# Writing the attention bias tables to memory straight from a 4-partition tile, in place of a copy of 18 KB and a read of that copy

## The chip, the cores and the metric

The kernel runs on one core of a Trainium2 chip. The metric is the device time of one execution, in microseconds (us). Engines are TensorE (PE), VectorE (DVE), ScalarE (ACT), GpSimd (POOL) and SyncE (SP); SP and POOL also issue the DMA transfers here. A "partition" is one of the 128 rows of the on-chip memory.

## The reference, cut to what matters

One layer, 512 tokens of width 1024: a mixer, then a mixture of 16 experts. The mixer projects the tokens with `w_in`, and part of the projection feeds 12 attention heads in three groups, whose scores get a bias from a small learned table, by the distance of query and key:

```python
bias = jnp.moveaxis(rel_bias[t5_bucket(dist * r)], -1, 0)      # rel_bias: 32 buckets x 12 heads
s = jnp.einsum('bnqchd,bnkchd->bnchqk', qb, kb).astype(jnp.float32) * (dh ** -0.5)
s = s + bias.astype(jnp.float32)
s = jnp.where(valid[None, :, None, None], s, -jnp.inf)
...
p = jnp.exp(s - m)
```

The other part goes through a gated depthwise convolution of 31 taps. Both branches are gated, summed and projected by `w_o`; a router then picks two experts for each token.

## The kernel before, in words

**The weight stream.** Weights come in chunks of 1 MB. SP issues the loads into three buffers (`raw_m`, line 370); the load of chunk n waits until DVE has finished with chunk n-3 (`lo_ready`). ACT rounds each chunk to a high part (`hi_m`, line 837) and DVE forms the rest (`lo_m`, line 1049); PE multiplies with both parts (lines 519 to 521). The mixer's PE work is written out as 58 steps; in the first 42 steps each chunk serves two steps. ACT and DVE follow the same step numbers in their own programs, and cut chunk n+1 in the first step of chunk n.

**The bias tables.** At step 2, PE multiplies a constant one-hot table (`btab`) by `rel_bias`, once for each of the three groups (line 592). ACT copies each result to `gsb` (line 923), a tile of 4 partitions (one for each head of a group), 3 groups and 384 floats. To give each query its own shifted view of that row, the row is laid down 128 times in DRAM: POOL first writes `gsb` to `grow` in DRAM (18 KB, line 443), waits for it, and then issues three DMAs, one for each group, that read each row of `grow` 128 times and write `gtab` (12 x 128 x 384 floats, lines 446 and 447). It waits for all three, and then issues six DMAs that read `gtab` with a row pitch of 383 floats, so that each partition gets the row shifted by one element, into `bm` and `bm12` (lines 450 and 454). POOL next waits for the end of the mixer.

**The use of the tables.** Attention is cut into 12 units (`UNIT_STEP`: the first four at steps 14 to 17). For unit u, PE computes the scores (line 544, `scores`), DVE adds the bias out of `bm` (line 1103, `add_bias`) and takes the maximum (line 1105), ACT takes the exponentials (line 885), DVE divides by the sum (lines 1112 and 1116, `normalise`), PE transposes (line 556) and multiplies by the values (line 571). The first `add_bias` waits for all six table loads (`bm_in`). `scores(u)` waits on PE until `add_bias(u-1)` is done, and `transpose_probs(u-1)`, which follows it on PE, until `normalise(u-1)` is done. On DVE the convolution's taps (line 1081) and the cut of the next chunk stand behind `add_bias` in program order.

Of the kernel before, what the change touches and what calls it, by code (L numbers as in the profile page):

```python
# [16 lines left out]
F32 = mybir.dt.float32  # L17
# [6 lines left out]
P = 128  # L24
# [5 lines left out]
NG = 3  # L30
DIL = (1, 4, 16)
HPG = 4
# [13 lines left out]
GTW = 384  # L46
# [79 lines left out]
def build(nc, x, w_in, w_attn_out, w_conv_out, w_o, conv_w, conv_b, conv_ln_g, conv_ln_b,  # L126
# [3 lines left out]
    with ctx:  # L130
# [3 lines left out]
        def at(name, shape, dt, kb):  # L134
            return nc.alloc_sbuf_tensor_at(name, shape, dt, offset=base + int(kb * KB)).ap()

        def sem(name):
            return ctx.enter_context(nc.semaphore(name))
# [28 lines left out]
        gsb = at("gsb", [HPG, NG, GTW], F32, 181.5)  # L167
# [77 lines left out]

        ps = ctx.enter_context(nc.psum_tensor("ps", [P, 8, S], F32)).ap()

        grow = nc.dram_tensor("grow", [HPG, NG, GTW], F32).ap()
        gtab = nc.dram_tensor("gtab", [NG * HPG, P, GTW], F32).ap()
        x1d = nc.dram_tensor("x1d", [S, D], F32).ap()  # L250
        yd = nc.dram_tensor("yd", [2 * S, D], F32).ap()
# [8 lines left out]
        relb_one, pad_zero = sem("relb_one"), sem("pad_zero")  # L260
        cw_T, cw_ready = sem("cw_T"), sem("cw_ready")
        xT_done, xh_ready, xl_ready = sem("xT_done"), sem("xh_ready"), sem("xl_ready")
        gt_mm, gt_sb, grow_out, gt_out, bm_in = (sem(n) for n in ("gt_mm", "gt_sb", "grow_out", "gt_out", "bm_in"))
        proj_done, proj_evac = sem("proj_done"), sem("proj_evac")
        glu_sig, glu_done = sem("glu_sig"), sem("glu_done")
        conv_op = sem("conv_op")
# [157 lines left out]
        def _(pool):  # L424
# [15 lines left out]


            pool.wait_ge(gt_sb, NG)
            pool.dma_start(grow, gsb).then_inc(grow_out, 16)
            pool.wait_ge(grow_out, 16)
            for g in range(NG):
                pool.dma_start(bass.AP(gtab.tensor, g * HPG * P * GTW, [[GTW, P], [P * GTW, HPG], [1, GTW]]),
                               bass.AP(grow.tensor, g * GTW, [[0, P], [NG * GTW, HPG], [1, GTW]])).then_inc(gt_out, 16)
            pool.wait_ge(gt_out, 16 * NG)
            for a in range(2):
                pool.dma_start(bm[:, a], bass.AP(gtab.tensor, a * P * GTW + P - 1,  # L450
# [1062 lines left out]
```

## Time and profile before

| | |
|---|---|
| median of 3 executions | 1124.11 us (1122.8 to 1124.87) |
| the profiled execution, own time | 1122.8 us |
| its span in the trace | 1120.9 us |
| PE, DVE, ACT, POOL busy | 91%, 77%, 55%, 9% |
| mixer until the last mixer chunk | roughly the first 380 us |

The span is the stretch between the first and the last instruction in the trace; the execution's own time is 1.9 us longer. PE is busy in nearly all of the span. So the thing to look for in this kernel is where PE stops: a change to a side engine or to a transfer matters when it makes PE, or the chain of ACT and DVE work that feeds PE, wait.

### The profile page before, as it was taken

How to read it: one execution, taken by the hardware profiler on the slowest of the kernel's cores; microseconds unless marked ns; L12 is line 12 of the kernel's file. 1: busy time of each engine (PE TensorE's matmuls, PEld its weight loads, DVE VectorE, ACT ScalarE, POOL GpSimd, SP SyncE). 2: the span in 40 equal slices, each digit the busy share in tenths (PEclk: the TensorE clock that was granted, in tenths of full speed). 3: DMA queues.
4: the chain of work that ended last, by engine and by line, in shares of the span. 5: the costliest groups of instructions: out<-in, count | busy, mean ns of one | idle time of the engine just before them, and what ended most of it. 6: DMA issues, size and time to landing. Idle time of an engine off the chain costs nothing.

```text
span 1120.9 us, 13480 instructions
## 1 busy us (share of the span) xinstructions
PE 1022.3 (91%) x4834; PEld 849.8 (76%) x4834; DVE 859.4 (77%) x928; ACT 617.7 (55%) x531; POOL 97.7 (9%) x79
## 2 busy tenths in 40 slices
PE   4999999999999993889999999999999999999730
PEld 3788797977868783678888888888888888888630
DVE  3388837374846586779989999899998999999738
ACT  3223415253453323457777777777777777777622
POOL 2110000000000031100111101111011110111014
PEclk8999999999989995789999999999999999999965
DMA  9542212122233645479999999999999999999141
GB/s 287 160 144 76 75 38 75 38 76 76 75 113 105 239 177 225 168 275 366 359 373 348 369 384 357 370 355 371 387 363 361 355 372 388 374 361 343 39 175 75
DMA packets 72192, 270.96 MB, mean 242 GB/s; under 512 B 7444, under 2 KB 28952, under 8 KB 54240
## 3 DMA queue, kind: packets, MB, share of 16 engines
q1 hardware_dynamic: 64352, 252.72, 60.1%
q0 software_dynamic: 7808, 17.80, 4.6%
q8 instruction: 21, 0.34, 0.1%
q14 instruction: 11, 0.09, 0.0%
HBM read 267.12 MB, written 15.48 MB: 252 GB/s over the span
## 4 chain that ended last, share of the span: by engine, by line
PE 84%; DVE 8%; DMA 3%; ACT 3%; issue 2%; SPq 0%; DVEq 0%; POOLq 0%; ACTq 0%
PE ps L771 34%; PE ps L795 17%; PE ps L519 9%; PE ps L520 8%; PE ps L521 8%; PE ps L756 1%; PE ps L746 1%; DMA raw_m<-in_w_in 1%; PE ps L806 1%; DVE ot L1217 1%; PE ps L544 1%; DVE stats L1229 1%; PE ps L627 1%; PE ps L571 1%; ACT hi_m L837 1%
## 5 line engine op out<-in xcount | busy, mean ns | idle before, releaser
L1247 DVE TENSOR_TENSOR lo_m<-raw_e,hi_m 128x2048 fp32r<-128x2048 f32 x102 | 233.5, 2290 | 24.4 <-ACT hi_m L968 22.6
L968 ACT ACTIVATE hi_m<-raw_e 128x2048 fp32r<-128x2048 f32 x102 | 195.5, 1919 | 73.5 <-PE ps L771 48.9
L1247 DVE TENSOR_TENSOR lo_e<-raw_e,hi_e 128x2048 fp32r<-128x2048 f32 x51 | 117.1, 2296 | 15.1 <-ACT hi_e L968 13.3
L519 PE MATMUL ps<-xh,hi_m 128*128 128x512 f32 x288 | 116.5, 405 | 10.2 <-DVE lo_m L1049 10.2
L968 ACT ACTIVATE hi_e<-raw_e 128x2048 fp32r<-128x2048 f32 x51 | 97.9, 1919 | 35.1 <-PE ps L795 18.4
L1049 DVE TENSOR_TENSOR lo_m<-raw_m,hi_m 128x2048 fp32r<-128x2048 f32 x28 | 64.1, 2291 | 66.2 <-ACT hi_m L837 66.1
L520 PE MATMUL ps<-xl,hi_m 128*128 128x512 f32 x288 | 114.3, 397 | 0.0
L521 PE MATMUL ps<-xh,lo_m 128*128 128x512 f32 x288 | 114.0, 396 | 0.0
L771 PE MATMUL ps<-hi_m,xeh 128*128 128x512 f32 x344 | 95.0, 399 | 2.4 <-DVE xel L1389 2.4
L771 PE MATMUL ps<-hi_m,xel 128*128 128x512 f32 x344 | 93.1, 393 | 0.0
L771 PE MATMUL ps<-lo_m,xeh 128*128 128x512 f32 x344 | 93.0, 393 | 0.0
L968 ACT ACTIVATE hi_m<-raw_m 128x2048 fp32r<-128x2048 f32 x34 | 65.3, 1920 | 40.6 <-PE ps L771 40.6
L1247 DVE TENSOR_TENSOR lo_m<-raw_m,hi_m 128x2048 fp32r<-128x2048 f32 x34 | 77.8, 2287 | 9.3 <-ACT hi_m L968 9.1
L1081 DVE SCALAR_TENSOR_TENSOR cacc<-hg,cwt,cacc 128x512 f32<-128x512 f32 x120 | 82.2, 746 | 0.0
L771 PEld LDWEIGHTS ps<-hi_m,xel 128*128 128x128 f32 x344 | 65.2, 190 | 13.9
L771 PEld LDWEIGHTS ps<-lo_m,xeh 128*128 128x128 f32 x344 | 65.2, 190 | 13.9
L771 PEld LDWEIGHTS ps<-hi_m,xeh 128*128 128x128 f32 x344 | 63.8, 190 | 15.2 <-DVE xel L1389 2.8
L519 PEld LDWEIGHTS ps<-xh,hi_m 128*128 128x128 f32 x288 | 55.4, 192 | 25.6 <-DVE lo_m L1049 10.4
L837 ACT ACTIVATE hi_m<-raw_m 128x2048 fp32r<-128x2048 f32 x28 | 53.5, 1910 | 35.0 <-PE ps L521 30.9
L483 POOL DMA_INDIRECT yd<-ye,sidx x17 | 19.2, 1127 | 529.3 <-DVE sidx L1385 483.5
L521 PEld LDWEIGHTS ps<-xh,lo_m 128*128 128x128 f32 x288 | 55.3, 192 | 12.0
L795 PE MATMUL ps<-hi_m,heh 128*128 128x512 f32 x200 | 63.9, 400 | 0.0
(256 smaller groups left out, 1913.1 us busy)
## 6 DMA issues: line engine op xcount, KB each, us to landing
raw_e<-in_expert_w_gate_up SPq DMA_DIRECT2D x85, 1024.0 KB, 6.8
raw_e<-in_expert_w_down SPq DMA_DIRECT2D x68, 1024.0 KB, 7.0
raw_m<-in_expert_w_gate_up SPq DMA_DIRECT2D x51, 1024.0 KB, 7.5
raw_m<-in_w_in SPq DMA_DIRECT2D x21, 1024.0 KB, 5.3
raw_m<-in_w_o SPq DMA_DIRECT2D x4, 1024.0 KB, 4.9
yt<-yd SPq DMA_DIRECT2D x4, 1024.0 KB, 8.0
gtab<-grow POOLq DMA_DIRECT2D x3, 768.0 KB, 8.6
xt<-in_x SPq DMA_DIRECT2D x4, 512.0 KB, 5.5
```

Of the source, the lines that this page charges most:

```text
L483: pool.indirect_dma_start(yd, bass.IndirectOffsetOnAxis(sidx[:, 0:1], 0), ye, None, bounds_check=2 * S - 1, oob_is_err=False).then_inc(y_o ...
L519: pe.matmul(dst, a, c, start=first, stop=False)
L520: pe.matmul(dst, a, d, start=False, stop=False)
L521: return pe.matmul(dst, b, c, start=False, stop=last)
L544: mm = pe.matmul(ps[:, 2 + a, m * w:(m + 1) * w], tokens(q, g, i), keys, start=True, stop=True)
L771: mm = pe.matmul(ps[:, k], rows[:, c], cols[:, k * 512:(k + 1) * 512], start=(c == 0 and n == 0), stop=(c == GU - 1 and n == 2))
L795: mm = pe.matmul(ps[:, 4 + half], rows[:, 2 * c + k], cols[:, k * D + half * 512:k * D + (half + 1) * 512], start=(c + k + n == 0), stop=( ...
L837: act.activation(hi_m[n % HM], raw_m[n % RM], ACT.Copy).then_inc(hi_ready, 1)
L968: act.activation(hi_e[q % HE], raw_e[q % RE], ACT.Copy).then_inc(hi_ready, 1)
L1049: dve.tensor_tensor(lo_m[n % HM], raw_m[n % RM], hi_m[n % HM].bitcast(F32), ALU.subtract).then_inc(lo_ready, 1)
L1081: dve.scalar_tensor_tensor(cacc[:, j], src, w, cacc[:, j], ALU.mult, ALU.add).then_inc(conv_op, 1)
L1247: dve.tensor_tensor(lo_e[q % HE], raw_e[q % RE], hi_e[q % HE].bitcast(F32), ALU.subtract).then_inc(lo_ready, 1)
```

## The change

The copy of `gsb` to DRAM and the wait for it are taken out, and `grow` with them. The three DMAs that write `gtab` now read the on-chip tile `gsb` itself, each of its four rows 128 times. Their number, the bytes that they write (768 KB each), their queue (POOL) and their destination stay; the order of the loops over the destination is now head, row, column, where it was row, head, column. Everything after them is the same.

```diff
-        grow = nc.dram_tensor("grow", [HPG, NG, GTW], F32).ap()
...
-        gt_mm, gt_sb, grow_out, gt_out, bm_in = (sem(n) for n in ("gt_mm", "gt_sb", "grow_out", "gt_out", "bm_in"))
+        gt_mm, gt_sb, gt_out, bm_in = sem("gt_mm"), sem("gt_sb"), sem("gt_out"), sem("bm_in")
...
             pool.wait_ge(gt_sb, NG)
-            pool.dma_start(grow, gsb).then_inc(grow_out, 16)
-            pool.wait_ge(grow_out, 16)
             for g in range(NG):
-                pool.dma_start(bass.AP(gtab.tensor, g * HPG * P * GTW, [[GTW, P], [P * GTW, HPG], [1, GTW]]),
-                               bass.AP(grow.tensor, g * GTW, [[0, P], [NG * GTW, HPG], [1, GTW]])).then_inc(gt_out, 16)
+                pool.dma_start(gtab[g * HPG:(g + 1) * HPG], bass.AP(gsb.tensor, gsb[:, g].offset,
+                               [list(gsb.ap[0]), [0, P], [1, GTW]])).then_inc(gt_out, 16)
             pool.wait_ge(gt_out, 16 * NG)
```

## Rows read from the trace of the kernel before

**Rows 1.** The page, parts 2 and 4: PE by slices of 28 us, and the ending chain.
```profile
PE   4999999999999993889999999999999999999730
...
PE 84%; DVE 8%; DMA 3%; ACT 3%; issue 2%; SPq 0%; DVEq 0%; POOLq 0%; ACTq 0%
```

**Rows 2.** Timeline of POOL, 38 to 60 us: start, duration, operation, [idle before <-releaser].
```profile
38.62 0.53 POOL L443 DMA_DIRECT2D grow<-gsb  x1 [29.36 <-ACT gsb L923]
41.05 2.26 POOL L446 DMA_DIRECT2D gtab<-grow  x3 [1.91 <-DMA grow<-gsb]
54.89 0.71 POOL L450 DMA_DIRECT2D bm<-gtab  x1 [11.57 <-DMA gtab<-grow]
...
57.72 1.41 POOL L454 DMA_DIRECT2D bm<-gtab  x2
```

**Rows 3.** DMA issues, 0 to 220 us: count, KB each, median us from issue to landing.
```profile
gtab<-grow POOLq DMA_DIRECT2D x3, 768.0 KB, 8.6
...
bm<-gtab POOLq DMA_DIRECT2D x4, 128.0 KB, 4.6
...
grow<-gsb POOLq DMA_DIRECT2D x1, 18.0 KB, 2.2
```

**Rows 4.** Timeline of DVE, around the first use of the tables.
```profile
97.12 6.05 DVE L1081 SCALAR_TENSOR_TENSOR cacc<-hg,cwt,cacc 128x512 f32<-128x512 f32 x9
104.66 0.69 DVE L1103 TENSOR_TENSOR sc<-ps,bm 128x512 f32<-128x512 f32 x1 [1.49 <-PE ps L544]
...
108.00 0.69 DVE L1116 TENSOR_TENSOR sc<-sc,rden 128x512 f32<-128x512 f32 x1
```

**Rows 5.** Timeline of PE, 98 to 118 us, attention's rows alone.
```profile
103.88 0.72 PE L544 MATMUL ps<-qk 64*128 64x128 f32 x8
...
110.20 1.14 PE L544 MATMUL ps<-qk 64*128 64x256 f32 x8
111.27 0.66 PE L556 MATMUL ps<-ident,sc 128*128 128x128 f32 x4
```

**Rows 6.** Windows: width, busy PE PEld DVE ACT POOL (x count), clock, DMA share, GB/s.
```profile
49.00:50.00 1.00, 1.00 (x6) 0.84 (x5) 0.41 (x1) 1.00 (x2) 0.00 (x0) 1.00 1.07 426
```

**Rows 7.** Chain of waits, 95 to 145 us: start, us, what.
```profile
104.66 0.70 DVE sc L1103
...
107.76 1.81 ACT hi_m L837
109.60 2.29 DVE lo_m L1049
...
134.80 1.23 DVE sc L1116
```

**Rows 8.** Windows around PE's first idle stretch, same columns as rows 6.
```profile
22.00:27.00 5.00, 5.00 (x12) 3.94 (x13) 3.78 (x4) 0.72 (x1) 0.00 (x0) 0.50 0.68 219
27.00:35.00 8.00, 8.00 (x36) 6.61 (x36) 0.00 (x0) 0.00 (x0) 0.00 (x0) 1.00 0.42 131
```

**Rows 9.** Waits of PE, 20 to 400 us: us in total, times, longest.
```profile
PE ps L519 <- DVE lo_m L1049: 10.2, 1, 10.2
...
PE ps L556 <- DVE sc L1116: 1.0, 2, 0.8
```

**Rows 10.** Weight chunk loads issued in 30 to 42.5 us, then in 60 to 80 us.
```profile
L370 SPq DMA_DIRECT2D raw_m<-in_w_in x1: 368/368/368, 42.5 to 42.5; - x1
...
DMA to landing us min/median/max: 14.1/14.1/14.1
...
L370 SPq DMA_DIRECT2D raw_m<-in_w_in x2: 368/368/368, 64.2 to 76.3; - x2
...
DMA to landing us min/median/max: 5.2/5.2/5.3
```

**Rows 11.** Timeline of ACT: its cuts of chunks 5 to 8.
```profile
71.21 1.91 ACT L837 ACTIVATE hi_m<-raw_m 128x2048 fp32r<-128x2048 f32 x1
...
82.09 1.91 ACT L837 ACTIVATE hi_m<-raw_m 128x2048 fp32r<-128x2048 f32 x1
...
92.97 1.91 ACT L837 ACTIVATE hi_m<-raw_m 128x2048 fp32r<-128x2048 f32 x1
...
107.66 1.90 ACT L837 ACTIVATE hi_m<-raw_m 128x2048 fp32r<-128x2048 f32 x1
```

## The prediction

> **What bounds the kernel now.** I read the page first. PE is at 9 tenths in nearly every slice, and the chain that ended last is 84% PE [rows 1]: time is gained or lost where PE starts or stops waiting. Then POOL's timeline, for the part that is edited. `grow` is issued at 38.62 us, the three `gtab` DMAs from 41.05, and they are waited for until 54.89; the last two table loads go out at 57.72 [rows 2] and take 4.6 us to land [rows 3]. Their second is issued 0.7 later, so the tables are on chip at 57.72 + 0.7 + 4.6 = 63.0 us. Then who needs them: DVE's first bias addition starts at 104.66, and the wait in front of it (1.49 us) ended on PE's scores, not on a transfer [rows 4]. So the table chain has 104.7 - 63.0 = 41.7 us to spare. Last, PE's waits between 20 and 400 us: one of 10.2 us for the first weight chunk, and very small ones; none on the tables [rows 9].
>
> **What is removed.** One DMA of 18 KB and its wait: the `gtab` issues move from 41.05 to 38.62, 2.4 us earlier [rows 2]. Worth nothing by itself, since it lies in front of 41.7 us of slack. The weight chunk that shares the DMA engines with the `gtab` traffic took 14.1 us to land where an undisturbed one takes 5.2 [rows 10]; it was issued at 42.5, so it was there at 56.6, and ACT did not cut it before 71.21 [rows 11]. Hence easing that contention gains nothing either. I see no place where this edit can make PE faster.
>
> **What is changed: who serves the reads.** Before, 3 x 768 KB = 2.36 MB are read from and written to DRAM, with the loop over 128 rows outermost. After, the same 2.36 MB are read out of four partitions, with the loop over four heads outermost. The trace of before has only one transfer out of these four partitions: `grow`, 18 KB in 2.2 us, or 8 GB/s [rows 3]. Nearly all of that is surely start and completion, so it is a far upper bound: 2.36 MB at 8.4 GB/s would be 281 us. The lower bound is the present rate, all three in 54.89 - 41.05 = 13.8 us [rows 2, 3]. Between the two I choose a mechanism. All 16 engines together, writing or reading all partitions, moved 426 GB/s in their best microsecond [rows 6], 26.6 GB/s for one sixteenth. Four partitions are 1/32 of the memory. If access to on-chip memory is divided over partitions as the traffic is over engines, the four rows cannot be read faster than one such share, whichever engines ask: 2.36 MB / 26.6 GB/s = 88.7 us. That is the value I take. It is nearer the middle of the bounds than either end, and it decides everything: the tables are late only if the three DMAs take longer than about 57 us (below), which is a rate under 41 GB/s.
>
> The rows do not prove this share. The Trainium skill speaks against the change here: SBUF — State Buffer, section "Door 1: The DMA port swizzle", says that the partition number decides which of 16 ports a DMA goes through, that partitions 0 to 3 all sit on one, and that 27.6 GB/s was measured there; an estimate by that page is 86 us for the 2.36 MB, where the present rate of the trace would make it 14. No row of this trace has a large transfer from so few partitions, so the trace neither agrees nor disagrees.
>
> **The sum.** The first `gtab` DMA is issued at 38.6. Traffic starts about 1.6 us behind an issue (an estimate: the whole of the 18 KB one took 2.2), so it ends at 38.6 + 1.6 + 88.7 = 128.9. The six table loads need what they need now, from 54.9 to 63.0, 8.1 us, plus some 0.6 for the semaphore to be seen: 137.6 us. DVE adds the first bias at 137.6 in place of 104.66: 32.9 us later. Behind that instruction on DVE stand the first maximum, two taps, `normalise` and the cut of chunk 8; ACT waits for the maximum before its own cut. PE runs step 14 to its end and then waits at the scores of unit 1, now at 110.20, and at the transposes of unit 0, now at 111.27, which want `normalise`, done at 108.7 [rows 4, 5]. PE's own slack is thus 2.6 us, but it is not kept: from 104.66 to about 136 the chain that sets the pace runs through DVE and ACT (bias, exponentials, cut, next bias) and not through PE [rows 7], so all of it shifts by the full 32.9 us and PE with it. Nothing later gives it back, because PE is full from there on. Then the clock: after PE's idle stretch of 10.2 us [rows 9] the granted clock was 0.50, and 12 matmuls took 5.00 us, where 36 took 8.00 at 1.00 [rows 8], so 12 x (0.417 - 0.222) = 2.3 us lost. A stall of 29 us would do the same; half of it should hide, since PE is not the pace-maker in those microseconds. I take 1.2 (0 to 2.3). Sum: 32.9 + 1.2 = 34.1 us.
>
> The profiled execution's own time is 1122.8, which gives 1156.9; it is 1.3 under the median of 1124.1, so against medians I predict 1158. Its own range is 1146 to 1172: the low end is a share half again as fast at the end or less start-up, the high end the rival that follows.
>
> **Rivals.**
> *Weight chunks starve too (slower still).* Chunk loads use the same DMA engines. If an engine that waits for slow reads of `gsb` holds up the chunk's packets, then the load issued at 42.5 does not land in time for 71.21 nor the one issued at 53.7 for 82.09 [rows 10, 11]. Even now the chunk took 14.1 us and landed only after the 13.8 us of `gtab` traffic had ended, so it got no better than an equal turn. In the worst form chunk 6 lands only after 128.9, say at 132; its cuts (1.9 + 2.3 us) and steps 12 and 13 (11 us) put the scores of unit 0 at about 148 instead of 103.9 [rows 5]: 44 us plus up to 2.3, so 1168 to 1170. In a mild form the chunks are 5 to 15 us late, and that hides under the late tables. Chance 0.22 for a cost over 40 us.
> *Not slower: the reads are spread well enough.* The price is decided by one number, the rate out of the four partitions. With four heads outermost, each DMA may get four engines instead of 16. At one sixteenth of 426 GB/s each, that is 106 GB/s: 22 us if all three share the same four, under 8 each if not. The tables then land at 38.6 + 1.6 + 22 + 8.7 = 71 us, 34 us early, and the time stays at 1124. It decides from 41 GB/s up: 38.6 + 1.6 + 57 + 8.7 = 105.9, which is 104.7 and about a microsecond of PE slack. For it speaks that on-chip memory answers faster than DRAM; against it, that the trace shows no such rate out of a few partitions. Chance 0.26.
> The Trainium skill has the rule behind the first half of this rival: DMA: Bandwidth & Descriptors, section "Why a DMA increments its semaphore by 16 and not by 1", says that the slowest dimension of both patterns sets how many engines are used, which here would be 4 and was 16. No row shows engine counts.
> *The edit gains.* Only if a shorter burst of DRAM reads speeds up a chunk that PE waits for; no wait of PE on a chunk exists there after the first [rows 9]. Chance 0.02.
> *Far slower.* Reads in single file, towards the 8 GB/s of `grow`: at 16 GB/s the tables would land at 196 us, 1124 + 91 = 1215. Chance 0.05.
>
> **How the numbers follow.** Late tables as summed 0.45, starved chunks 0.22, hidden 0.26, gain 0.02, far slower 0.05. Predicted is the likeliest, 1158. What this kernel's measurement can tell from no change is about 0.2%, 2.2 us. Faster 0.02; within it 0.25; slower 0.73 (a part of the hidden case is a table that comes a few us late). As the hidden case holds a quarter, the range has to reach it: 1122 to 1172 leaves out some 0.1. Given that it is slower at all, 1146 to 1172.
>
> **What the profile after would show.** POOL's wait for `gtab` grows from 11.6 us to about 88, ending near 129; the windows between 45 and 128 show the DMA engines busy at a low GB/s; DVE's L1103 starts near 138 with a wait of some 30 us that ends on a DMA; PE stands still from about 110 to 142, then a few microseconds with clock 0.50; after 145 every row is the same, shifted by 33 to 35. If chunks starve, ACT's cuts at 71 and 82 wait for DMA, and PE stops ahead of 104. It would be wrong if `bm` loads are issued before 97 us: then four partitions give over 41 GB/s. It would also be wrong if a later stage had slack I have not seen and gave part of the 33 us back.

## The result and the profile after

The changed kernel takes 1181.47 us (median of 4, 1180.31 to 1185.01), where the kernel before takes 1123.45 (median of 4 beside it). The ratio is 1.0526, with a 95% interval of 1.0506 to 1.0547: 58 us slower. The forecast was 1158, in a range of 1122 to 1172. The direction was right; the loss was 58 us and not 34, and the time lies outside the range.

The page of the changed kernel, its span, PE and the granted clock by slices of 29.5 us. Where the kernel before had a 9 for PE in each of these slices [rows 1], the third to fifth now read 7, 0 and 3:
```profile
span 1180.4 us, 13479 instructions
...
PE   4970399999999999568999999999999999999840
...
PEclk8995699999999899668999999999999999999965
```

POOL's timeline of the changed kernel answers to [rows 2]. The three table writes are issued at 39.33, and POOL waits 91 us for them instead of 11.6:
```profile
39.33 3.30 POOL L443 DMA_DIRECT2D gtab<-gsb  x3 [30.05 <-ACT gsb L920]
133.65 0.77 POOL L447 DMA_DIRECT2D bm<-gtab  x1 [91.02 <-DMA gtab<-gsb]
...
136.59 1.44 POOL L451 DMA_DIRECT2D bm<-gtab  x2
```

That is close to what the sum said (88.7 us of transfer, ending at 128.9). But the stop of PE is elsewhere. Timeline of ACT, then of DVE, of the changed kernel; line 834 is the cut of a weight chunk (837 before), line 1100 the bias addition (1103 before), so they answer to [rows 11] and [rows 4]:
```profile
132.80 1.91 ACT L834 ACTIVATE hi_m<-raw_m 128x2048 fp32r<-128x2048 f32 x1 [60.78 <-DMA raw_m<-in_w_in]
```
```profile
163.22 0.69 DVE L1100 TENSOR_TENSOR sc<-ps,bm 128x512 f32<-128x512 f32 x1
```

ACT stood 60.8 us in front of chunk 5, the one that it cut at 71.21 before. And the bias addition has no wait at all in front of it: it comes 58.6 us later than before, but the tables, on chip at 136.59 + 0.7 + 4.2 = 141.5, had then been there for 22 us. DVE never waited for the tables. The chunk loads and PE's waits of the changed kernel (loads issued in 30 to 50 us; then PE's waits from 20 to 440 us) answer to [rows 10] and [rows 9]:
```profile
L369 SPq DMA_DIRECT2D raw_m<-in_w_in x1: 368/368/368, 43.2 to 43.2; - x1
...
DMA to landing us min/median/max: 89.6/89.6/89.6
```
```profile
PE ps L516 <- DVE lo_m L1046: 64.5, 2, 54.8
```

The load of chunk 5 was issued at 43.2 and landed at 132.8, 0.9 us before POOL saw the end of the table writes. Chunks 6 and 7, issued at 54.4 and 64.9, took 81.2 and 73.6 us and landed right behind. PE, which had chunk 4 and what came before, stopped at 82.3 and went on at 137.1: the longest of the two waits above (the other, 9.7 us, is the one for the first chunk, which [rows 9] has too). PE's timeline around the stop, and the chain of waits over it:
```profile
81.88 0.39 PE L518 MATMUL ps<-xh,lo_m 128*128 128x512 f32 x1
137.09 0.79 PE L516 MATMUL ps<-xh,hi_m 128*128 128x512 f32 x1 [54.83 <-DVE lo_m L1046]
```
```profile
71.45 61.33 another core or an unknown queue
...
132.80 1.92 ACT hi_m L834
...
134.74 2.29 DVE lo_m L1046
137.04 7.95 DVE cacc L1078 x12
```
The chain puts the stretch of 61.33 us down to an unknown queue; the row of ACT above names what it waited for, a weight load. Behind it the chain runs through the cuts and the convolution's taps on DVE, and comes to the bias addition without touching POOL.

Windows of the changed kernel (columns as in [rows 6]): during the slow reads some twelve of the 16 DMA engines count as busy, later eight (shares of 0.73 and 0.50), and together they move 32 and 33 GB/s, hardly more than one sixteenth of the 426 GB/s of their best microsecond before [rows 6]. The last row is the restart at the low clock level (1.2 GHz, granted 0.50):
```profile
90.00:100.00 10.00, 0.00 (x0) 0.00 (x0) 0.00 (x0) 0.00 (x0) 0.00 (x0) 0.50 0.73 32
...
110.00:120.00 10.00, 0.00 (x0) 0.00 (x0) 0.00 (x0) 0.00 (x0) 0.00 (x0) 0.50 0.50 33
...
135.00:140.00 5.00, 2.91 (x7) 2.33 (x8) 5.00 (x6) 2.57 (x3) 3.03 (x5) 0.50 0.96 297
```

The account of the 59.5 us of span: 54.8 PE's stop. About 0.7 was there before the change acts: ACT's three copies to `gsb` already start 0.7 later in this execution. About 1.9 for the clock: ACT evacuates step 10 at 144.48 instead of 87.04, 57.4 later, and 57.4 - 54.8 - 0.7 = 1.9. Then 1.1 because DVE, which owed the convolution's taps, came to the first bias addition behind PE instead of ahead of it (no wait where [rows 4] has 1.49). With that the first bias addition is 58.6 us later. The remaining 0.9 comes behind it and was not traced.

### The profile page after: what moved, and what is told of

The parts are those of the page before. It is cut to its first block, busy times and chain, and to the rows that moved or that the text cites. A ratio compares the mean times of both kernels' runs of the same rounds, so it can differ in the third digit from the quotient of the medians.

```text
span 1180.4 us, 13479 instructions
## 1 busy us (share of the span) xinstructions
PE 1025.2 (87%) x4834; PEld 852.0 (72%) x4834; DVE 859.4 (73%) x928; ACT 617.7 (52%) x531; POOL 98.1 (8%) x78
## 4 chain that ended last, share of the span: by engine, by line
PE 79%; DVE 9%; another core or an unknown queue 5%; DMA 3%; ACT 2%; issue 1%; SPq 0%; DVEq 0%; POOLq 0%; ACTq 0%
PE ps L768 32%; PE ps L792 16%; PE ps L516 8%; PE ps L517 7%; PE ps L518 7%; DVE cacc L1078 2%; PE ps L753 1%; DMA raw_m<-in_w_in 1%; PE ps L743 1%; PE ps L803 1%; DVE lo_m L1046 1%; PE ps L541 1%; DVE ot L1214 1%; PE ps L568 1%
## 5 line engine op out<-in xcount | busy, mean ns | idle before, releaser
L516 PE MATMUL ps<-xh,hi_m 128*128 128x512 f32 x288 | 117.8, 409 | 64.5 <-DVE lo_m L1046 64.5
L517 PEld LDWEIGHTS ps<-xl,hi_m 128*128 128x128 f32 x288 | 56.0, 195 | 11.1
```

The source lines that it names most:

```text
L516: pe.matmul(dst, a, c, start=first, stop=False)
L517: pe.matmul(dst, a, d, start=False, stop=False)
```

## The experiments

Most kernels here ran once. Unless said otherwise they are compared with the span of the kernel before, 1120.9 us, or with its median in all runs beside the first set, 1123.0 (17 executions, 1120.68 to 1125.37). Beside the later sets the kernel before ran once each: 1118.99 us beside the slow reads with punctual tables, the late tables and the dose, 1124.11 beside the doubled reads, ScalarE's queue and the 16 rows, 1122.11 beside the long pieces. A difference of up to about 5 us between two single executions is therefore not read.

**Is it the loop order, or the place of the source?** The copy in DRAM is kept, and only the order of the loops is that of the change.
```diff
-  pool.dma_start(bass.AP(gtab.tensor, g * HPG * P * GTW, [[GTW, P], [P * GTW, HPG], [1, GTW]]),
-                 bass.AP(grow.tensor, g * GTW, [[0, P], [NG * GTW, HPG], [1, GTW]]))
+  pool.dma_start(gtab[g * HPG:(g + 1) * HPG],
+                 bass.AP(grow.tensor, g * GTW, [[NG * GTW, HPG], [0, P], [1, GTW]]))
```


> The copy of 18 KB to DRAM stays as in the kernel before; only the loop order of the three table writes is that of the change (head, row, column; before: row, head, column). Theory A (the four source partitions are read through one share of the on-chip memory's paths, 26 GB/s): the source is DRAM here, so the wait for the three writes is under 30 us instead of 91, the tables land by 80 us, and the time is within 3 us of before. Theory B (four outermost rows mean few DMA engines, and these few are slow with pieces of 1536 B, whatever the source): the wait is about 90 us again, chunk 5 lands about 90 us after its issue, and the time is near 1181 us.

Measured 1123.06 us. POOL's wait is 16.6 us:
```profile
61.48 0.76 POOL L450 DMA_DIRECT2D bm<-gtab  x1 [16.61 <-DMA gtab<-grow]
```
The loop order costs 6 us more of transfer than the order before (19.9 us from first issue to end instead of 13.8), and no time that can be seen. It is the source that makes it slow.

**Does the number of shares set the rate?** Four source rows as in the change, but 4 or 32 partitions apart. `relw` is `rel_bias` with each head's column repeated, so that the multiplication leaves each head's row in 4 or 32 partitions of `gsb`.
```diff
-  pe.matmul(ps[0:HPG, 5 + g, 0:GTW], relb[:, HPG * g:HPG * (g + 1)], btab[:, g], ...)
+  pe.matmul(ps[0:16, 5 + g, 0:GTW], relw[:, 16 * g:16 * (g + 1)], btab[:, g], ...)      # 128 in the second kernel
...
-  [list(gsb.ap[0]), [0, P], [1, GTW]]
+  [[4 * gsb.ap[0][0], HPG], [0, P], [1, GTW]]                                             # 32 * in the second kernel
```


> Reads come from the on-chip tile as in the change, still four source rows, head outermost, same bytes; but the four rows lie in partitions 0, 4, 8 and 12 instead of 0, 1, 2 and 3 (the small multiplication writes each head's row four times). Theory A (one share of the paths for four neighbouring partitions, other shares for partitions four apart; the Trainium skill, SBUF — State Buffer, section on the DMA port swizzle, has this rule): four shares, so 2.36 MB at 4 x 26 GB/s is 23 us and the time is within 3 us of before. Theory B (four source rows or four engines are slow as such): 90 us and about 1181 us.

> As the run with rows four apart, but the four source rows lie in partitions 0, 32, 64 and 96. By the page's table of ports these are two shares, not four: an estimate of 45 us for the three writes, tables on chip at about 94 us, chunk 5 late by a few us: 1124 to 1135 us. If distance between partitions alone mattered, as for the rows four apart: 23 us and 1124. If four source rows are slow as such: 90 us and 1181.

A third kernel reads 16 neighbouring rows, each 32 times, and a fourth all 128 rows, each 4 times:
```diff
+  pool.dma_start(bass.AP(gtab.tensor, g * HPG * P * GTW, [[32 * GTW, 16], [GTW, 32], [1, GTW]]),
+                 bass.AP(gsb.tensor, gsb[:, g].offset, [list(gsb.ap[0]), [0, 32], [1, GTW]]))
...
+  pool.dma_start(bass.AP(gtab.tensor, g * HPG * P * GTW, [[4 * GTW, P], [GTW, 4], [1, GTW]]),
+                 bass.AP(gsb.tensor, gsb[:, g].offset, [list(gsb.ap[0]), [0, 4], [1, GTW]]))
```


> The source rows stand in 16 neighbouring partitions (each head's row four times), each read 32 times; 16 outermost rows, so up to 16 engines instead of 12, and by the share theory the same four shares as the run with rows 0, 4, 8 and 12. If the shares set the rate: 22 to 28 us for the three writes as there (27.7 us of wait), within 3 us of before. If the number of source rows or of engines sets it: 16 instead of 4 rows would make it 8 to 10 us.

> Each head's row stands in 32 partitions (128 in all) and each partition is read four times; no copy to DRAM. Same 2.36 MB. Theory A and B both expect an undisturbed transfer: three writes in 8 to 14 us, tables on chip at 56 to 62 us. The table chain then has 43 us or more to spare, so the time is that of before within 0.2% (1121 to 1126 us). If taking the copy out gained something by itself, it would show here as more than 2 us faster.

The end of POOL's wait, one row of each kernel's timeline, in the order rows 4 apart, rows 32 apart, 16 rows, 128 rows:
```profile
68.58 0.76 POOL L452 DMA_DIRECT2D bm<-gtab  x1 [27.67 <-DMA gtab<-gsb]
```
```profile
92.36 0.77 POOL L452 DMA_DIRECT2D bm<-gtab  x1 [50.72 <-DMA gtab<-gsb]
```
```profile
64.40 0.74 POOL L452 DMA_DIRECT2D bm<-gtab  x1 [24.01 <-DMA gtab<-gsb]
```
```profile
47.92 0.73 POOL L453 DMA_DIRECT2D bm<-gtab  x1 [7.55 <-DMA gtab<-gsb]
```

| source rows | shares, by the Trainium skill's table of ports | first issue to end, us | GB/s for 2.36 MB | time, us |
|---|---|---|---|---|
| 4, partitions 0 to 3 (the change) | 1 | 39.33 to 133.65 = 94.3 | 25 | 1181.47 |
| 4, at 0, 32, 64, 96 | 2 | 38.33 to 92.36 = 54.0 | 44 | 1138.67 |
| 4, at 0, 4, 8, 12 | 4 | 37.61 to 68.58 = 31.0 | 76 | 1124.34 |
| 16, at 0 to 15 | 4 | 38.47 to 64.40 = 25.9 | 91 | 1122.32 |
| 128 | 16 | 38.14 to 47.92 = 9.8 | 241 | 1122.07 |

Four source rows gave 25, 44 or 76 GB/s, so their number does not set the rate; nor does the distance between them, for rows 32 apart are slower than rows 4 apart. The rates are ordered as the shares are. The Trainium skill, SBUF — State Buffer, section "Door 1: The DMA port swizzle", has this rule: the partition number decides the port, and partitions 0 and 32 go through one port, 64 and 96 through another. The 44 GB/s agree with two shares, but no run here shows which of these rows are paired; its 27.6 GB/s for partitions 0 to 3 stands beside the 25 here, which include start and completion. Two things stay open: 16 rows in four shares were faster than 4 rows in four shares (91 against 76 GB/s), and 128 rows gave 9.6 times the rate of the change, not 16 times. Rows 32 apart cost 15.7 us over 1123.0, more than the 0 to 11 expected. The reason is already the one below: PE waited 13.3 us for chunk 5, which took 48.0 us to land.

The kernel with 128 rows ran 12 times, the kernel before 17 times beside it: 1122.07 and 1123.0, ratio 0.9993, interval 0.9982 to 1.0004. It takes the copy out as the change does and is neither faster nor slower within 0.2%. Its tables were on chip at 50.78 + 0.7 + 3.0 = 54.5 instead of 63.0, and nobody was waiting.

**Late tables or starved chunks?** First, slow reads without late tables: the tables are made as before, and the transfers of the change run behind them into a tensor that nobody reads.
```diff
+  for g in range(NG):
+      pool.dma_start(spare[g * HPG:(g + 1) * HPG], bass.AP(gsb.tensor, gsb[:, g].offset,
+                     [list(gsb.ap[0]), [0, P], [1, GTW]])).then_inc(spare_out, 16)
```


> The tables are made as in the kernel before and are on chip at 63 us. Behind them, from 59 us on, the three DMAs of the change (four partitions, heads outermost, 2.36 MB) write to a spare DRAM tensor that nobody reads. So nothing waits for tables, and the slow reads only share the DMA engines with the weight chunks. Starving theory: chunk 7, issued at 64, lands only when the reads end, near 150; PE stops at step 14 (104 us) until about 154: 1124 + 50 = 1170 to 1176. Late-tables theory (the loss comes through the bias tables): 1124.

Measured 1184.95 us. Loads issued in 56 to 66 us, and the waits of PE:
```profile
L371 SPq DMA_DIRECT2D raw_m<-in_w_in x1: 367/367/367, 65.0 to 65.0; - x1
...
DMA to landing us min/median/max: 91.0/91.0/91.0
```
```profile
PE ps L524 <- DVE lo_m L1054: 54.9, 1, 54.9
```
The whole loss is there with the tables in place at about 64 us: 62 us over 1123.0, and 66 over the execution beside it, where the change lost 58. Most of it is PE's wait of 54.9 us for chunk 7. The slow reads were in progress some 6 us longer than I had put down (chunk 7 landed at 156).

Then late tables without slow reads:
```diff
   pool.wait_ge(grow_out, 16)
+  pool.wait_ge(proj_done, 14)
```


> As the kernel before, but POOL begins the three table writes only when step 13 is done on PE (103.7 us). The reads are from DRAM and quick; only the tables are late. They land at 103.7 + 13.8 + 8.1 = 126 us, or up to 130 with a chunk in between, so the first bias addition is 21 to 25 us late. If lateness of the tables costs its full length, as predicted: 1124 + 22 to 26, about 1148. If half of it is given back later: about 1136.

Measured 1139.42 us, span 1137.5. DVE's first bias addition, and PE's two waits:
```profile
122.84 0.69 DVE L1104 TENSOR_TENSOR sc<-ps,bm 128x512 f32<-128x512 f32 x1 [19.85 <-DMA bm<-gtab]
```
```profile
PE ps L545 <- DVE sc L1104: 13.6, 1, 13.6
PE ps L557 <- DVE sc L1117: 2.3, 3, 1.2
```
Tables 18.2 us late (122.84 - 104.66) cost 16.6 us against the span of 1120.9, and 20.4 us against the execution beside it (1139.42 - 1118.99). So the price is about the full length of the delay, and single executions tell it no finer. The tables came 3 to 7 us sooner than expected, and the price of a late table was close to what the sum assumed. It is just not what the change pays.

**The dose.** One or two of the three groups read from the four partitions, the others as before.
```diff
+  if g < NG - 1:      # NG - 2 in the second kernel
       pool.dma_start(... grow ...)                                      # as before
+  else:
+      pool.dma_start(... [list(gsb.ap[0]), [0, P], [1, GTW]] ...)      # as in the change
```


> Two groups as in the kernel before, the third read from the four partitions: 0.79 MB of slow reads at 26 GB/s, 30 us, ending near 73. Starving theory: chunk 5 (issued 42.5, wanted at 71) lands near 73, chunk 6 soon after: 1124 to 1130. Theory that a third of the slow reads costs a third of the loss: 1143.

> One group as in the kernel before, two read from the four partitions: 1.57 MB of slow reads, 60 us, ending near 103. Starving theory: chunk 5 lands near 103, PE resumes at 107 where it would have stopped at 82: 1124 + 25 to 28, about 1150. If the chunk gets every second turn on a DMA engine, it lands near 75 and the loss is under 10 us.

Measured 1128.45 and 1151.01 us. Chunk 5, in the one and in the other (issued at 44.5 and at 42.8):
```profile
DMA to landing us min/median/max: 36.1/36.1/36.1
```
```profile
DMA to landing us min/median/max: 58.8/58.8/58.8
```
One slow transfer ends when POOL goes on at 79.8 and the chunk lands at 80.6; of two, 105.6 and 101.6. So the loss is 5, 28 and 58 us for one, two and three (against the execution beside the first two, 9 and 32). A load that landed 36.1 us after its issue was nearly free, since the chunk is issued at 42.5 and ACT wants it only at 71.21 [rows 10, 11]; from there on each microsecond counts: 22.7 us more of landing for 23 us more of loss, then 30.8 for 30. A third of the reads did not cost a third of the loss. In the run with one slow transfer only about a quarter of the engines was held (the share of 0.27 in this window of it), and that was enough to keep the chunk 36.1 us from landing, for a chunk is complete only with its last part:
```profile
60.00:70.00 10.00, 10.00 (x46) 8.29 (x45) 6.70 (x9) 2.52 (x2) 0.00 (x0) 1.00 0.27 37
```

**Wait to the end, or take turns?** With one, two and three slow transfers chunk 5 landed within about 4 us of their end, which could mean that it waits for all of them. Doubled:
```diff
+  for g in range(NG):     # behind the three table writes, on the same queue
+      pool.dma_start(spare[g * HPG:(g + 1) * HPG], ...).then_inc(spare_out, 16)
```


> The changed kernel, and behind its three table writes on the same queue the same three transfers again into a spare tensor: 4.72 MB of slow reads, 180 us from 39 on, ending near 220. In the changed kernel chunk 5 (64 pieces of 1 KB on each engine) landed 0.8 us ahead of the end of the reads (128 pieces on each of 12 engines). Theory W (a chunk on a blocked engine waits for all slow reads that were queued): chunk 5 lands near 220 and the time is near 1123 + 145 = 1268. Theory T (turns on each engine, one chunk piece for every two slow ones, so that 64 met 128 by coincidence): chunk 5 lands when 128 slow pieces are through on its slowest engine, at 133 to 165, and the time is between 1190 and 1235.

Measured 1259.12 us. Chunk 5 took 125.9 us and landed at 168.3, chunk 6 landed at 183.1 and chunk 7 only at 231.5; the DMA share was near 1 until 170 and still near 0.5 from 190 to 230. So chunk 5 did not wait for everything that was queued, but the time, +136 us, lies nearer to theory W's 1268 than to T's range, because PE stopped three times, for 128.9 us in all, the last time for chunk 7. Neither theory has both numbers.

The same bytes as one transfer with 4608-byte pieces:
```diff
-  for g in range(NG):
-      pool.dma_start(gtab[g * HPG:(g + 1) * HPG], ...)
+  pool.dma_start(bass.AP(gtab.tensor, 0, [[P * NG * GTW, HPG], [NG * GTW, P], [1, NG * GTW]]),
+                 bass.AP(gsb.tensor, gsb.offset, [list(gsb.ap[0]), [0, P], [1, NG * GTW]]))
```


> The three table writes as one: four partitions, 128 times the whole row of 4608 B (three groups at once), 2.36 MB as before, by one DMA instead of three; the table loads read the same values at other addresses. Share theory: the wait stays about 90 us, with 4 engines busy (DMA share 0.25) instead of 12 (0.75). What a chunk gets on a blocked engine: in the changed kernel 64 chunk pieces met 128 slow ones of 1536 B and landed with the end. If the engine serves whole pieces in a fixed ratio of two slow to one, it is again the end: chunk 5 lands near 130 and the time is near 1181. If a turn is limited in bytes, so that one 4608 B piece takes the place of two of 1536 B, chunk 5 lands after 64 of the 128, near 86, and chunk 6 near 130: PE stops twice and the time is near 1170. If the chunk gets through at once, under 1150.

Measured 1173.05 us. ACT's cuts of chunks 5 and 6:
```profile
103.43 1.91 ACT L834 ACTIVATE hi_m<-raw_m 128x2048 fp32r<-128x2048 f32 x1 [33.97 <-DMA raw_m<-in_w_in]
133.54 1.91 ACT L834 ACTIVATE hi_m<-raw_m 128x2048 fp32r<-128x2048 f32 x1 [27.22 <-DMA raw_m<-in_w_in]
```
The transfer took as long as the three (POOL went on at 132.65), with a DMA share of 0.25: four engines, at the same rate as twelve. Chunk 5 landed 29 us before its end, and PE stopped twice, for 28.0 and 17.4 us. So an engine does serve both queues in turns.

The counts of DMA packets in the two traces show the turns. In columns of queue, packets, MB and share, q0 carries the table writes and q1 the weight chunks. First the run with long pieces from 62 to 96 us, then the changed kernel from 110 to 124 us:
```profile
q0 software_dynamic: 186, 0.86, 23.5%
q1 hardware_dynamic: 187, 0.19, 1.6%
```
```profile
q0 software_dynamic: 83, 0.38, 48.4%
q1 hardware_dynamic: 83, 0.08, 1.7%
```
The chunks get one packet for each packet of the table writes, but theirs has about 1 KB and the other 4.6 KB. (From 70 to 90 us in the changed kernel they get less, 58 packets for 117.) The table writes are 2.36 MB, thus some 512 packets of 4.6 KB, or 43 on each of twelve engines; an undisturbed chunk is 1040 packets, 65 on each of 16. One for one, a held engine has passed no more than 43 of its 65 chunk packets when the slow reads end, and the chunk lands with that end, as it did. With 128 table packets on each of four engines the 65 get through earlier, as they did. The limit in bytes had put chunk 5 at 86 us, and it was 103: from 48 to 51.5 us the trace has no chunk packet at all, and why the turns began late is open.

Is it the engine that is held, or do the chunk's own writes into partitions 0 to 3 queue behind the reads there? The packets of chunk 5 in its first 11 us bear on it: the run with long pieces from 40 to 51.5 us, then the changed kernel from 43 to 54.
```profile
q1 hardware_dynamic: 780, 0.79, 22.3%
```
```profile
q1 hardware_dynamic: 260, 0.26, 7.0%
```
780 packets are the parts of twelve engines, and 260 those of four. Both kernels read the same four partitions, but with four engines busy on the slow reads 260 of the chunk's 1040 packets stood, and with twelve busy 780 did. What stood follows the engines that the slow reads use, not the partitions that they read.

**Is it the issuing engine?**
```diff
-  pool.dma_start(gtab[g * HPG:(g + 1) * HPG], ...)
+  act.wait_ge(gt_sb, NG)      # on ScalarE, behind its three copies to gsb
+  act.dma_start(gtab[g * HPG:(g + 1) * HPG], ...)
```


> The changed kernel, but the three table writes are issued by ScalarE and not by GpSimd; same source, order and bytes. If the four partitions set the rate (share theory), the wait is again about 90 us and the chunks starve: about 1181 us. If GpSimd's way of issuing is what made them slow or blocked the weight stream, the time falls by 20 us or more.

Measured 1169.29 us. POOL goes on at 133.53, 95.6 us after the first issue: the rate is the same, as a window in the middle of it shows (0.22 of the engines busy, 25 GB/s):
```profile
60.00:70.00 10.00, 0.00 (x0) 0.00 (x0) 0.00 (x0) 0.00 (x0) 0.00 (x0) 0.50 0.22 25
```
About 1181 us had been expected for the share theory. The loss has another form and is 12 us smaller. ScalarE was held in issuing the three transfers:
```profile
37.89 40.97 ACTq L919 DMA_DIRECT2D gtab<-gsb  x3
78.99 1.91 ACT L830 ACTIVATE hi_m<-raw_m 128x2048 fp32r<-128x2048 f32 x1 [41.12 <-issue]
```
Its next instruction began at 78.99 (the idle time is put down to issuing), and PE stood 34.8 us for that. Then four chunk loads, issued from 83 to 118, took 21 to 42 us each. So the slow rate is not GpSimd's doing, and moving the transfers to ScalarE's queue is no remedy: 46 us are still lost.

## Why the prediction was wrong, point by point

- *Taking out the copy is worth nothing.* Right: 128 rows without the copy, ratio 0.9993.
- *The four partitions give one sixteenth of the best rate, 26.6 GB/s, 88.7 us.* Right as a mechanism and in size: 94.3 us with start and completion, and 54.0, 31.0 and 9.8 us for more shares. The tables were on chip at 141.5 instead of 137.6.
- *Late tables cost their full length.* Right within what single executions tell: 16.6 to 20.4 us for 18.2 when nothing else is late. But it was never paid.
- *The step that failed* is the choice that late tables decide, with the weight chunks only "5 to 15 us late, and that hides under the late tables". The chunks were 60 us late, and it was the late tables that were hidden, by 22 us. The kernel with slow reads and punctual tables lost 62 us; that settles it. The two losses overlap and do not add: with punctual chunks the tables, on chip at 141.5, would still have held DVE from 104.66 on, an estimate of some 36 us from these rows, so the sum was the price of a path that exists but did not decide.
- *The rival "weight chunks starve too"* was the true case, at 0.22, and its price was too low. Its signs came true: ACT's cut of 71 us waited for a DMA, and PE stopped at 82.3, ahead of 104. But it let chunk 5 through and gave chunk 6 to the end of the reads: 44 us. Chunk 5 itself came with the end. PE stopped at step 10 and not at step 12, two steps of 5.5 us earlier, which is 11 of the missing 14 us. The row was there: the chunk that took 14.1 us had landed only behind the quick table writes [rows 10]. I read it as "no better than an equal turn", which is what the packet counts show, but did not work out what an equal turn means: 43 table packets pass on an engine while the chunk needs 65 turns, so chunk 5 cannot land before the reads end.
- *The clock* took 1.9 us where 1.2 (0 to 2.3) was said: PE restarted at a granted 0.50 after its stop, and it was the pace-maker in step 10.

## What to carry to other kernels

A transfer that nobody waits for still has a price when its source is narrow: it holds DMA engines that the other transfers are spread over (four held engines were enough here), and each of those is as late as its last part. Before moving a read from DRAM to a few neighbouring partitions of on-chip memory, divide the bytes by one sixteenth of the best rate in the trace, and compare the answer with the lead of every stream that runs meanwhile, not only with the slack of the transfer's own reader. Spreading the source over 128 partitions costs a wider weight tile in one small multiplication, and a small copy on GpSimd to make it, and the transfer is hidden again; it gains nothing over the copy in DRAM (ratio 0.9993).

## What the runs showed that was not expected

- Twelve engines, four engines, GpSimd's or ScalarE's queue: 2.36 MB out of partitions 0 to 3 took 94 to 96 us in each. The engines' busy share (about 0.73, 0.25, 0.22) says nothing about progress then.
- ScalarE was held for 41 us in issuing three transfers of 512 pieces each from the four partitions, and SP, in the changed kernel, for 64.5 us in the issue of chunk 7's load, while the two loads before it had not landed.
- With four outermost rows read from DRAM, the same 2.36 MB took 61.48 - 41.55 = 19.9 us instead of 13.8.
